# Low halves of the key/value weights on VectorE instead of GpSimd, in a decoder layer on eight cores

## The chip, the cores and the metric

The kernel runs on all eight cores of one Trainium2 chip. Each core has TensorE (PE), VectorE (DVE), ScalarE (ACT), GpSimd (POOL) and SyncE (SP), which here issues the transfers of weights. The metric is the device time of the slowest core in microseconds, the median of several runs.

## The reference

One layer of a decoder: a projection of the input x (512 positions, 1024 channels) feeds a gated convolution, a diagonal complex state-space model (SSM) and a cross-attention into 256 memory tokens. Their outputs are merged by sigmoid gates, projected and normalised; a squared-ReLU MLP with its own normalisation follows. Cut to what matters here:

```python
proj = x @ w_in                                    # gates, conv, u (SSM), q
bu = einsum(u, bbar)                               # complex, 32 groups, 64 states each
s_t = abar * s_(t-1) + bu_t                        # the scan over positions
y_s = gelu(Re(C s_t) + d * u)
k, v = split(mem @ w_kv)                           # (256 x 1024) @ (1024 x 1024)
y_c = softmax(q k^T * scale) v @ w_xattn_out
merged = g0 * y_a + g1 * glu(y_s) + g2 * y_c
x = LN(alpha * x + merged @ w_out)
x = LN(alpha * x + relu(x @ w_up + b_up)**2 @ w_down + b_down)
```

All tensors are float32.

## The kernel before

Each core computes 64 of the 512 positions; nothing is exchanged. For the SSM each core also computes the state that its positions start from, out of the preceding positions (a window of 512, in four chunks of 128), so every core runs the same program on its own window.

**Weights** come as 70 units of 1 MB (128 partitions x 2048 floats), in the order of use, through a ring of eight slots and five further rooms that other tensors leave in the course of the kernel. SyncE issues every unit in order, each as soon as the unit before it in that slot is no longer needed (`freed`, L600), and a wait of one unit holds up all later ones. Behind the key/value units the order is: units into the four slots that those leave (freed by their low halves), one into `u_room` (after `acc_used`, the end of the recurrence), one into `bu_room` (after `bu_done`), two into `x_room` (after the last product of the key/value stage), then the ring again.

**Split products.** Where the plain product isn't used, a weight half (128 x 1024) is split: ScalarE writes a rounded high half (fp32r, L760), another engine subtracts it from the raw half and gets the low half, and TensorE sums three products (`mm3`, L295 to L297). Three buffers of each kind serve in turn, so the high half i + 3 waits until TensorE is through with half i. `u1` and the four `ch` units (halves 0 to 9) get their low halves from VectorE (`split_lo`, L960), the four `kv` units (halves 10 to 17) from GpSimd (L728).

**The engines around the change.** Each engine has one order, written by hand:
- TensorE: the products of the SSM's chunk sums (L444, `m_done`), then the key/value product: eight halves of 12 matmuls each. Behind the fifth half stand the 16 matmuls of L465 (`bu`), which wait for `m_read` of the third recurrence step, since they overwrite its banks. Then gate 2, scores, convolution, and the rest.
- GpSimd: the powers of the SSM's decay (L701 to L712), the phase table (L715 to L723, needed from L1066 on), then the eight subtractions, then a copy of the decays (`mags`, L732) and small work.
- VectorE: the memory's halves (L1025 to L1034), then the state recurrence over chunk sums, three steps of eight operations of 128 x 256 (L1042 to L1053) and a last part (L1054 to L1062, `acc_used`). Then it waits for `bu_done` and goes on with the scan.
- ScalarE: the first three key/value high halves ahead of and behind the copy of `bqT` (L820 to L823), then the other five (L824).

Of the kernel before, what the change touches and what calls it, by code (L numbers as in the profile page):

```python
# [21 lines left out]
F32 = mybir.dt.float32  # L22
F32R = mybir.dt.float32r
I32 = mybir.dt.int32
ALU = mybir.AluOpType
# [50 lines left out]
SPLIT_BUFS = 3  # L76
SPLIT_UNITS = [FIRST["u1"]] + [FIRST["ch"] + i for i in range(4)] + [FIRST["kv"] + i for i in range(4)]
N_DVE_HALVES = 2 * 5
# [58 lines left out]
def build(nc, xT_in, mem_in, units_in, ssm_in, c_in, vec_in, const_in, bias_in, out):  # L137
    with ExitStack() as stack:
# [9 lines left out]
        def part(region, at, *dims):  # L148

            n = int(np.prod(dims))  # L150
            flat = region[:, at:at + n]
            if len(dims) == 1:
                return flat
            names = "abcd"[:len(dims)]
            return flat.rearrange(f"p ({' '.join(names)}) -> p {' '.join(names)}", **dict(zip(names[1:], dims[1:])))

        KS = KD // 2
# [42 lines left out]
        w_hi = [part(w_parts, i * HALF_UNIT, HALF_UNIT) for i in range(SPLIT_BUFS)]  # L200
        w_lo = [part(w_parts, (SPLIT_BUFS + i) * HALF_UNIT, HALF_UNIT) for i in range(SPLIT_BUFS)]
# [39 lines left out]
        s = namedtuple("Semaphores", SEMAPHORES)(*[stack.enter_context(nc.semaphore(n)) for n in SEMAPHORES])  # L241
# [22 lines left out]
        def raw_half(n, i):  # L264
            return places[PLACE[n]][:, i * HALF_UNIT:(i + 1) * HALF_UNIT]
# [394 lines left out]
        def _(pool):  # L660
# [62 lines left out]
            pool.memset(small[:, 40:41], 0.0).then_inc(s.phases_ready, 1)  # L723


            for i in range(N_DVE_HALVES, 2 * len(SPLIT_UNITS)):
                pool.wait_ge(s.hi_ready, i + 1)
                pool.tensor_tensor(w_lo[i % SPLIT_BUFS], raw_half(SPLIT_UNITS[i // 2], i % 2), w_hi[i % SPLIT_BUFS].bitcast(F32),  # L728
                                   ALU.subtract).then_inc(s.kv_lo, 1)

            pool.wait_ge(s.m_done, 1)
            link(pool.tensor_copy(mags, sm[:, MAG, :].unsqueeze(2).broadcast_to([P, PAIRS, OWN + 1])))  # L732
# [166 lines left out]
        def _(dve):  # L899
            links = [0]  # L900

            def link(ins):

                ins.then_inc(s.dve_chain, 1)
                links[0] += 1
                dve.wait_ge(s.dve_chain, links[0])

            def tt(dst, a, b, op):
                link(dve.tensor_tensor(dst, a, b, op))  # L909

            def sv(i):
                return sm[:, i, :]
# [41 lines left out]
            dve.tensor_tensor(ai, sv(MAG), sv(SIN), ALU.mult).then_inc(s.a_ready, 1)  # L954
            dve.wait_ge(s.a_ready, 2)

            def split_lo(first, end):
                for i in range(first, end):
                    dve.wait_ge(s.hi_ready, i + 1)
                    dve.tensor_tensor(w_lo[i % SPLIT_BUFS], raw_half(SPLIT_UNITS[i // 2], i % 2), w_hi[i % SPLIT_BUFS].bitcast(F32),  # L960
                                      ALU.subtract).then_inc(s.lo_ready, 1)


            for i in range(2):
                dve.wait_ge(s.x_hi, i + 2)
                dve.tensor_tensor(xl[:, 2 * i:2 * i + 2, :], raw_kts(FIRST["x1"], S)[:, 2 * i:2 * i + 2, :],
                                  xh[:, 2 * i:2 * i + 2, :].bitcast(F32), ALU.subtract).then_inc(s.x_lo, 1)
                split_lo(i, i + 1)
# [25 lines left out]
            for c, src in enumerate((br, bi)):  # L994
                for g in range(2):
                    h = slice(g * NST, (g + 1) * NST)
                    dve.tensor_copy(Bd[h, c, :, g, :], src[h]).then_inc(s.bd_ready, 1)

            split_lo(2, N_DVE_HALVES)


# [40 lines left out]
            for a, (fr, fi) in enumerate(((sv(A128R), sv(A128I)), (sv(A128R), sv(A128I)), (sv(A64R), sv(A64I))), start=1):  # L1042
                fr, fi = fr.unsqueeze(2).broadcast_to(dims), fi.unsqueeze(2).broadcast_to(dims)
                dve.tensor_tensor(a2, xr, fr, ALU.mult)
                dve.tensor_tensor(a3, xi, fi, ALU.mult)
                dve.tensor_tensor(a4, xr, fi, ALU.mult)
                tt(a5, xi, fr, ALU.mult)
                dve.tensor_tensor(a0, a2, a3, ALU.subtract)
                tt(a1, a5, a4, ALU.add)
                dve.tensor_tensor(a0, a0, mr[:, :, a, :], ALU.add)  # L1050
                dve.tensor_tensor(a1, a1, mi[:, :, a, :], ALU.add).then_inc(s.m_read, 1)
                dve.wait_ge(s.m_read, a)
                xr, xi = a0, a1  # L1053
            dve.tensor_tensor(a2, a0, br, ALU.mult)  # L1054
            dve.tensor_tensor(a3, a1, bi, ALU.mult)
            dve.tensor_tensor(a4, a0, bi, ALU.mult)
# [3 lines left out]
            dve.wait_ge(s.e_out, 2 * CB)  # L1060
            link(dve.tensor_reduce(turn_r[:, :, 0:1], a2, axis=AX.X, op=ALU.add))
            dve.tensor_reduce(turn_i[:, :, 0:1], a4, axis=AX.X, op=ALU.add).then_inc(s.acc_used, 1)  # L1062


            dve.wait_ge(s.bu_done, 1)
# [170 lines left out]
```

## Time and profile before

| | us |
|---|---|
| median of 3 runs | 263.75 |
| the three runs | 264.29, 262.43, 263.75 |
| span of the profiled execution, core 1 (slowest) | 263.3 |
| spans of the eight cores | 256.3 to 263.3 |
| PE busy | 226.8 (86%) |
| DVE busy | 121.9 (46%) |
| POOL busy | 96.3 (37%) |
| ACT busy | 62.4 (24%) |
| read from memory by a core | 77.22 MB |

The span is the time from the first to the last instruction on the slowest core; the profiled execution has no other time of its own here, and the median is that of runs beside it. Busy times of an engine include what it waits for within an instruction.

### The profile page before, as it was taken

The page shows a single profiled execution, that of the slowest core. Times are in us where ns is not written, and L with a number is a line of the kernel's source. Part 1 is how long each engine was busy: PE and PEld are TensorE (multiplying, and loading weights), DVE is VectorE, ACT ScalarE, POOL GpSimd, SP SyncE. Part 2 cuts the span into 40 slices and gives each one's busy share as a digit, 9 for nine tenths or more (in the row PEclk, how much of TensorE's full clock was granted, in tenths as well). Part 3 has the DMA queues.
Part 4 walks back from the last instruction along what each step waited for, and adds up shares of the span by engine and source line. Part 5 has one row for each costly group of instructions (what it writes and reads, how often), then busy time and mean ns, then how long its engine had stood idle before and what let it go on. Part 6 is the DMA issues. An engine that isn't in the chain of part 4 may idle for free.

```text
span 263.3 us, 2873 instructions; the slowest of 8 cores (256.3 to 263.3 us)
## 1 busy us (share of the span) xinstructions
PE 226.8 (86%) x1130; PEld 116.3 (44%) x1130; DVE 121.9 (46%) x204; ACT 62.4 (24%) x101; POOL 96.3 (37%) x124
## 2 busy tenths in 40 slices
PE   0299899999999309999999999997999999997681
PEld 0146787543567307888634633433333333331220
DVE  0658999409814699996994132005001022110005
ACT  1066137701029101330134430502002022100000
POOL 3134889999879997873104000000000000000000
PEclk9999999999888655888888888886788888999997
DMA  7999999999999985443989999999999999999941
GB/s 177 218 348 332 291 311 334 340 335 322 352 337 324 343 302 187 162 159 146 312 270 311 331 346 326 357 329 345 340 342 345 334 346 330 326 337 344 304 167 40
DMA packets 12142, 77.68 MB, mean 295 GB/s; under 512 B 1488, under 2 KB 1872, under 8 KB 3296
## 3 DMA queue, kind: packets, MB, share of 16 engines
q1 hardware_dynamic: 11520, 76.81, 88.3%
q10 hardware_dynamic: 608, 0.67, 1.0%
q8 instruction: 9, 0.15, 0.2%
q14 instruction: 5, 0.04, 0.1%
HBM read 77.22 MB, written 0.26 MB: 294 GB/s over the span
## 4 chain that ended last, share of the span: by engine, by line
PE 49%; POOL 26%; DMA 16%; DVE 5%; issue 3%; ACT 1%; SPq 0%; DVEq 0%
PE ps L313 29%; DMA u_room<-in_units 10%; DMA ring<-in_xT 5%; POOL tmp L671 4%; POOL tmp L674 4%; PE ps L295 4%; PE ps L296 3%; PE ps L297 3%; POOL powers L673 3%; POOL powers L672 3%; POOL powers L670 3%; POOL powers L675 2%; PE ps L288 2%; PE ps L319 2%; POOL phase_r L672 2%
## 5 line engine op out<-in xcount | busy, mean ns | idle before, releaser
L313 PE MATMUL ps<-ring,x_room 128*64 128x512 f32 x160 | 41.0, 663 | 3.8 <-DMA ring<-in_units 3.8
L295 PE MATMUL ps<-w_parts,x_parts 128*128 128x512 f32 x72 | 31.3, 434 | 12.0 <-POOL w_parts L728 10.7
L296 PE MATMUL ps<-w_parts,x_parts 128*128 128x512 f32 x72 | 30.3, 420 | 0.0
L297 PE MATMUL ps<-w_parts,x_parts 128*128 128x512 f32 x72 | 30.1, 419 | 0.0
L760 ACT ACTIVATE w_parts<-ring 128x1024 fp32r<-128x1024 f32 x19 | 20.0, 1059 | 40.3 <-PE ps L297 37.8
L313 PEld LDWEIGHTS ps<-ring,x_room 128*64 128x64 f32 x160 | 11.9, 150 | 31.3 <-issue 24.7
L1163 DVE TENSOR_SCALAR x_room<-ps,vec 128x64 f32<-128x64 f32 x16 | 4.5, 284 | 41.6 <-PE ps L288 41.2
L313 PE MATMUL ps<-ring,xo 128*64 128x512 f32 x96 | 23.5, 642 | 0.0
L295 PEld LDWEIGHTS ps<-w_parts,x_parts 128*128 128x128 f32 x72 | 14.9, 207 | 17.9 <-issue 13.3
L728 POOL TENSOR_TENSOR w_parts<-ring,w_parts 128x1024 fp32r<-128x1024 f32 x8 | 19.6, 2462 | 4.3 <-ACT w_parts L760 4.2
L1133 DVE BATCH_NORM_STATS2 small<-ps 128x6 f32<-128x512 f32 x2 | 1.4, 700 | 37.6 <-PE ps L335 25.1
L356 PE MATMUL ps<-ring 128*128 128x512 f32 x16 | 8.6, 702 | 11.5 <-DMA ring<-in_units 11.5
L297 PEld LDWEIGHTS ps<-w_parts,x_parts 128*128 128x128 f32 x72 | 15.0, 208 | 3.3
L296 PEld LDWEIGHTS ps<-w_parts,x_parts 128*128 128x128 f32 x72 | 15.0, 208 | 2.8
L760 ACT ACTIVATE x_room<-ps 128x512 f32<-128x512 f32 x13 | 7.5, 598 | 35.8 <-PE ps L313 32.9
L960 DVE TENSOR_TENSOR w_parts<-ring,w_parts 128x1024 fp32r<-128x1024 f32 x10 | 13.9, 1424 | 0.5 <-ACT w_parts L760 0.4
L313 PEld LDWEIGHTS ps<-ring,xo 128*64 128x64 f32 x96 | 7.2, 145 | 14.7 <-issue 14.7
L356 PEld LDWEIGHTS ps<-ring 128*128 128x128 f32 x16 | 3.6, 233 | 15.7 <-issue 15.7
L319 PE MATMUL ps<-biases,sel 128*64 128x512 f32 x32 | 10.0, 688 | 0.0
L866 ACT ACTIVATE small<-small 128x1 f32<-128x1 f32 x2 | 0.4, 203 | 39.3 <-DVE small L1137 39.3
L313 PE MATMUL ps<-ring,powers 128*64 128x512 f32 x32 | 9.3, 700 | 0.0
L909 DVE TENSOR_TENSOR u_room<-u_room 128x256 f32<-128x256 f32 x4 | 9.0, 2260 | 0.0
(224 smaller groups left out, 347.7 us busy)
## 6 DMA issues: line engine op xcount, KB each, us to landing
ring<-in_units SPq DMA_DIRECT2D x53, 1024.0 KB, 16.2
x_room<-in_units SPq DMA_DIRECT2D x6, 1024.0 KB, 18.6
u_room<-in_units SPq DMA_DIRECT2D x3, 1024.0 KB, 16.7
bu_room<-in_units SPq DMA_DIRECT2D x3, 1024.0 KB, 17.1
kv_room<-in_units SPq DMA_DIRECT2D x2, 1024.0 KB, 15.0
ring<-in_xT SPq DMA_DIRECT2D x2, 512.0 KB, 9.4
ring<-in_units SPq DMA_DIRECT2D x2, 512.0 KB, 12.4
ring<-in_xT SPq DMA_DIRECT2D x1, 1024.0 KB, 16.0
```

The source lines that it names most:

```text
L295: pe.matmul(dst, lhs[0], rhs[0], start=start, stop=False)
L296: pe.matmul(dst, lhs[0], rhs[1], start=False, stop=False)
L297: return pe.matmul(dst, lhs[1], rhs[0], start=False, stop=stop)
L313: last = pe.matmul(ps[h * OWN:(h + 1) * OWN, b, :], rows, w[:, h * HALF:(h + 1) * HALF], start=start, stop=stop)
L319: last = pe.matmul(ps[h * OWN:(h + 1) * OWN, b, :], sel[:, row + h, :], biases[:], start=start, stop=stop)
L356: pe.matmul(bank(U_BANK + a), x_rows[:, a * P:(a + 1) * P], w, start=kt == 0, stop=False)
L671: link(pool.tensor_tensor(t, ai, bi, ALU.mult))
L672: link(pool.tensor_tensor(dr, dr, t, ALU.subtract))
L674: link(pool.tensor_tensor(t, ai, br, ALU.mult))
L728: pool.tensor_tensor(w_lo[i % SPLIT_BUFS], raw_half(SPLIT_UNITS[i // 2], i % 2), w_hi[i % SPLIT_BUFS].bitcast(F32), ALU.subtract).then_inc ...
L760: act.activation(dst, src, ACT.Copy).then_inc(done, 1)
L960: dve.tensor_tensor(w_lo[i % SPLIT_BUFS], raw_half(SPLIT_UNITS[i // 2], i % 2), w_hi[i % SPLIT_BUFS].bitcast(F32), ALU.subtract).then_inc( ...
```

## The change

GpSimd's loop over the eight key/value halves goes away. VectorE does the same eight subtractions, by `split_lo` with another semaphore (`kv_lo`, for which TensorE and SyncE wait as before): halves 0 and 1 behind the first recurrence step, half 2 behind the second, 3 and 4 behind the third, 5 to 7 behind the end of the recurrence, ahead of the wait for `bu_done`. GpSimd's copy of the decays now follows the phase table directly.

```diff
@@ gpsimd
-            for i in range(N_DVE_HALVES, 2 * len(SPLIT_UNITS)):
-                pool.wait_ge(s.hi_ready, i + 1)
-                pool.tensor_tensor(w_lo[i % SPLIT_BUFS], raw_half(SPLIT_UNITS[i // 2], i % 2), w_hi[i % SPLIT_BUFS].bitcast(F32),
-                                   ALU.subtract).then_inc(s.kv_lo, 1)
@@ vector
-            def split_lo(first, end):
+            def split_lo(first, end, done=s.lo_ready):
                 for i in range(first, end):
                     dve.wait_ge(s.hi_ready, i + 1)
                     dve.tensor_tensor(w_lo[i % SPLIT_BUFS], raw_half(SPLIT_UNITS[i // 2], i % 2), w_hi[i % SPLIT_BUFS].bitcast(F32),
-                                      ALU.subtract).then_inc(s.lo_ready, 1)
+                                      ALU.subtract).then_inc(done, 1)
+
+            def split_kv(first, end):
+                split_lo(N_DVE_HALVES + first, N_DVE_HALVES + end, s.kv_lo)
@@ the recurrence's loop over a = 1, 2, 3
                 dve.wait_ge(s.m_read, a)
                 xr, xi = a0, a1
+                split_kv(*((0, 2), (2, 3), (3, 5))[a - 1])
@@ behind the recurrence
             dve.tensor_reduce(turn_i[:, :, 0:1], a4, axis=AX.X, op=ALU.add).then_inc(s.acc_used, 1)
+            split_kv(5, 2 * KS)
```

## Rows read from the trace of the kernel before

**Rows 1.** Page, part 2, span in 40 slices: granted TensorE clock, DMA share.

```profile
PEclk9999999999888655888888888886788888999997
DMA  7999999999999985443989999999999999999941
```

**Rows 2.** Cores: span and granted clock of each.

```profile
core 1: 263.3 us, clock 0.861
...
core 5: 259.0 us, clock 0.967
```

**Rows 3.** Chain that ended last, core 1, 86 to 99 us: start, length, what.

```profile
88.20 1.05 POOL phase_r L670
...
95.97 2.33 POOL w_parts L728
```

**Rows 4.** Engine busy by stretch, core 1.

```profile
87.00:98.40 11.40, 0.79 (x24) 0.64 (x20) 10.43 (x13) 0.00 (x0) 10.79 (x11) 0.57 0.95 324
98.40:130.00 31.60, 31.56 (x114) 25.82 (x116) 28.78 (x29) 5.30 (x5) 18.27 (x9) 0.76 0.54 181
160.00:200.00 40.00, 38.65 (x156) 14.33 (x154) 5.57 (x14) 5.76 (x10) 0.00 (x0) 0.79 1.00 338
```

**Rows 5.** Engine busy by stretch, core 4.

```profile
98.40:130.00 31.60, 31.60 (x143) 22.70 (x144) 31.22 (x28) 9.31 (x12) 16.27 (x9) 0.99 0.73 229
```

**Rows 6.** Chain that ended last, core 1, 220 to 264 us.

```profile
227.16 27.35 DMA u_room<-in_units
```

**Rows 7.** Chain that ended last, core 4, 220 to 258 us.

```profile
216.85 30.89 DMA kv_room<-in_units
```

**Rows 8.** Timeline of TensorE, core 1, around the key/value product.

```profile
98.44 0.76 PE L295 MATMUL ps<-w_parts,x_parts 128*128 128x512 f32 x1 [10.65 <-POOL w_parts L728]
...
103.57 0.43 PE L295 MATMUL ps<-w_parts,x_parts 128*128 128x512 f32 x1
...
116.17 4.37 PE L465 MATMUL ps<-bu_room 128*128 128x256 f32 x16
```

**Rows 9.** Timeline of VectorE, core 1, the state recurrence.

```profile
87.83 0.42 DVE L1044 TENSOR_TENSOR u_room<-ps,sm 128x256 f32<-128x256 f32 x1 [6.02 <-PE ps L444]
...
91.26 0.41 DVE L1051 TENSOR_TENSOR u_room<-u_room,ps 128x256 f32<-128x256 f32 x1
...
92.21 1.29 DVE L1045 TENSOR_TENSOR u_room<-u_room,sm 128x256 f32<-128x256 f32 x1
...
98.50 2.58 DVE L909 TENSOR_TENSOR u_room<-u_room 128x256 f32<-128x256 f32 x1
...
103.85 0.41 DVE L1046 TENSOR_TENSOR u_room<-u_room,sm 128x256 f32<-128x256 f32 x1
...
117.69 0.42 DVE L1062 TENSOR_REDUCE powers<-u_room 128x16 f32<-128x256 f32 x1
```

**Rows 10.** Instructions of L960 on VectorE, core 1: count, ns least/median/most.

```profile
L960 DVE TENSOR_TENSOR w_parts<-ring,w_parts x10: 1225/1409/1676, 25.7 to 46.7; 128x1024 fp32r<-128x1024 f32 x10
```

**Rows 11.** Timeline of VectorE and GpSimd, core 1, 59 to 70 us.

```profile
63.12 2.01 DVE L909 TENSOR_TENSOR uo_room<-uo_room 128x256 f32<-128x256 f32 x1
...
62.88 1.97 POOL L673 TENSOR_TENSOR powers<-powers 128x1008 f32<-128x1008 f32 x1
```

**Rows 12.** Timeline of ScalarE, core 1, with its DMA queue.

```profile
84.34 2.00 ACT L760 ACTIVATE w_parts<-ring 128x1024 fp32r<-128x1024 f32 x2
103.78 1.06 ACT L760 ACTIVATE w_parts<-ring 128x1024 fp32r<-128x1024 f32 x1 [17.44 <-PE ps L297]
...
130.03 0.37 ACTq L826 DMA_DIRECT2D split_room<-in_c  x1
```

**Rows 13.** Timeline of ScalarE and VectorE, core 4.

```profile
122.57 0.37 ACTq L826 DMA_DIRECT2D split_room<-in_c  x1
...
84.40 0.42 DVE L1044 TENSOR_TENSOR u_room<-ps,sm 128x256 f32<-128x256 f32 x1 [4.91 <-PE ps L444]
```

**Rows 14.** SyncE's DMA issues, core 1.

```profile
119.89 0.33 SPq L651 DMA_DIRECT2D ring<-in_units  x1
```

## The prediction

> **What bounds the kernel now.** I read the spans of the cores first, then the page's slices, then the stretches, and last the chain of waits and the timelines. The slowest core is core 1, at 263.3 us; core 5 needs 259.0 us at a higher granted clock [rows 2]. Every time below is of core 1 unless another is named.
>
> The DMA digits of the page are what to look at: 9 nearly everywhere, and 5, 4, 4, 3 in the 16th to 19th slice, 98.7 to 125 us; behind these they are back at 8 or 9 [rows 1]. The stretches give the amounts: DMA is busy 0.95 of 87.0 to 98.4 us, 0.54 of 98.4 to 130.0 us and 1.00 of 160 to 200 us [rows 4]. So the weights are read without a pause except around the key/value product. The chain of waits that ended last closes with a transfer issued at 227.16 us that lands 27.35 us later, at 254.5 us; only small work follows [rows 6]. TensorE looks full (38.65 of 40.00 us) [rows 4], but the last thing it waits for is this transfer. The tail is a fixed queue of bytes behind the moment at which the stream runs again without gaps.
>
> Two cores support that. Core 1 ends its key/value product at 130.03 us [rows 12] and its last transfer lands at 254.5 us: 124.5 us. Core 4 ends the product at 122.57 us [rows 13] and has its last landing at 216.85 + 30.89 = 247.74 us [rows 7]: 125.2 us. Their granted clocks in the stretch are 0.76 and 0.99 [rows 4, 5], yet what follows has one length. A microsecond taken from the end of the key/value product should be a microsecond of the kernel.
>
> What holds that product up is in the chain of waits: GpSimd works through its phase table (steps such as 1.05 us at 88.20), and only then, at 95.97 us, makes the first low half, in 2.33 us [rows 3]. TensorE starts at 98.44 us after 10.65 us of idleness, released by just that [rows 8]. ScalarE had two further high halves under way at 84.34 us [rows 12], so high halves, raw weights and memory parts are all there.
>
> **Part 1, the first low half.** VectorE gets its recurrence input at 87.83 us. Its first step ends with the instruction at 91.26 us, 0.41 us long, so at 91.7 us [rows 9]. The moved subtraction has the form of the ten that VectorE makes already: 1225 ns at the least, 1409 median, 1676 at most, the latter beside GpSimd work [rows 10]. Unhindered it would end at 92.9 us; beside a GpSimd step in progress it first waits. How much: the 256-element operations of VectorE are 0.41 us alone and 1.29 us beside the phase steps [rows 9], and at 63.12 us one takes 2.01 us beside a GpSimd operation of 1.97 us [rows 11]. So a VectorE operation with two operands in SBUF waits out the GpSimd one. The step running at 91.7 us ends about 0.3 us later, so I take 93.2 us, and 93.3 us for the first matmul: 98.44 - 93.3 = 5.1 us earlier.
>
> The Trainium skill, "SBUF — State Buffer", section "Who interferes with whom", says that a VectorE instruction with two SBUF inputs and a GpSimd one that reads SBUF exclude each other for a whole instruction; by the trace they do (2.01 beside 1.97 us). The Trainium skill, "Perfetto Trace Analysis", section "Optimizing Scalar/DVE Operations", speaks against the change: with VectorE saturated, work belongs elsewhere, and moves between these two engines might not help. By that rule the 5.1 us would come back as lateness of VectorE.
>
> **Part 2, whether VectorE keeps up.** VectorE is busy for 28.78 of the 31.60 us of the product [rows 4], but much of that is waiting inside instructions: 2.58 us at 98.50 beside a GpSimd subtraction against 0.41 us at 103.85, when GpSimd rests [rows 9]. The change removes those subtractions. Then a recurrence step costs its own time: the first took 91.7 - 87.8 = 3.9 us with one stretched operation (0.9 us too much), so 3.0 us.
>
> TensorE needs (116.17 - 103.57)/48 = 0.2625 us a matmul, 3.15 us a half of 12; the first half, at the lower clock (a mean of 0.57 granted in the stretch before [rows 4]), takes 103.57 - 98.44 = 5.13 us [rows 8]. VectorE, from 93.2 us:
> - second low half: it shares turns with GpSimd's remaining three phase steps; 1.2 us without a wait, 2.2 with a whole step. About 95.1 us.
> - second recurrence step: two stretched operations until GpSimd ends near 97.5 us and its copy of the decays (which no longer stands behind the subtractions) near 98.6 us. 3.0 us plus about 2.4: 100.5 us. Third low half: 101.7 us.
> - third step 3.0 us, fourth low half 1.2: 106.0 us. Fifth: 107.2 us.
>
> TensorE: first half 93.3 to 98.4, second to 101.6, third to 104.9. The fourth waits until 106.1: a new stall of 1.2 us. Fourth and fifth half to 112.4; the matmuls of L465 as before (116.17 to about 120.4, 4.2 us [rows 8]) to 116.6. The rest of the recurrence, some 3.2 us, and three subtractions would be through at 114 us: the last waits for ScalarE's last high half, 1.06 us [rows 12] behind the fifth product half, 113.5, plus 1.2 = 114.7 us, still ahead of its use. Three halves at 3.15 end at 126.1 us. Against 130.03: 3.9 us earlier. The start gives 5.1, VectorE takes back 1.2.
>
> Bounds: if GpSimd's phases hardly hinder (1.23 us for each subtraction), the fourth half comes at 104.9 and 4.9 us are left; if each subtraction waits out a phase step (2.2 us) and the copy costs another, it comes at 106.6 and 3.4 are left. The clock gives nothing in itself: with the first half at 3.15 us, TensorE only waits sooner for VectorE.
>
> **Part 3, the queues.** SyncE's transfers go out in order, each when its room is free. Of the four key/value units the last is freed now when GpSimd is through with it: 119.89 us [rows 14]. It will be freed at 114.7; the three others 2 to 5 us earlier too. The recurrence room follows (VectorE is through at 110 instead of 118.1 us [rows 9]), the room behind L465 4 us earlier, and the two that wait for the whole product at 126.1. None goes out later, and the queue is filled from then on as before. GpSimd's wait for the end of the product and ScalarE's transfer of C at 130.03 us shift as well. Behind VectorE's new waits stand only its own recurrence and the reading of L465, which comes later. This costs nothing; if VectorE were 2 us later than worked out, L465 would still cover the end of the recurrence.
>
> **The sum.** 263.3 - 3.9 = 259.4 us span. The median of the three runs, 263.75, stands 0.45 us above the profiled span: 259.8 us. Faster cores gain less: at full clock the two halves before the stall take about 2.5 us each (3.15 x 0.8, the digit 8 of core 1 against full speed [rows 1]), so TensorE reaches the fourth half 1.3 us sooner, the stall is 2.5 us and the gain 2.6 us. Core 4 gets its recurrence input at 84.40 us [rows 13], in the same relation to the product. Core 5 would be at 256.4 us and core 1 remains the slowest.
>
> **The rivals.**
> A, hidden anyway: the transfers end when the memory has given all bytes, whatever the product does: 263.7 us. For it: the DMA share of 1.00 after 160 us. Against it: 0.54 over 31.6 us is some 14 us without transfer, and the equal 124.5 and 125.2 us.
> B, partial: VectorE comes some 2 us later at the fourth half than worked out, from waits per instruction between recurrence and subtraction, or some gap opens later in the stream: 261.5 us.
> C, slower: VectorE is the bound. If its operations stay as long without GpSimd's subtractions, the recurrence behind its first step lasts as before from 91.7 to 117.69 + 0.42 = 118.1 us, 26.4 us [rows 9], and eight subtractions at the 2.4 us that GpSimd needs for one [rows 3] lie between: 91.7 + 26.4 + 19.2 = 137.3 us for the last, 140.5 us for the product's end, 10.5 us late, 274.2 us in all. It decides from the point where VectorE loses more than 5.1 us to TensorE in total. Against it: 0.41 us at 103.85 [rows 9], in a pause of GpSimd. For it: VectorE has no idle time in the stretch. This is what the rule of the Trainium skill on a saturated VectorE amounts to.
> D, more: the first subtractions cost nothing extra: 258.8 us, inside the forecast.
>
> **How the numbers follow.** A change of about 1% (2.6 us) is what a measurement of this kernel can tell from none. Forecast with D 0.75, A 0.09, B 0.11, C 0.05. Most of B lies near the bound and half of it counts as faster. Faster by over 1%: 0.80; within 1%: 0.15; slower: 0.05. The range: 4.9 us of gain and 1 us of scatter (the three runs span 1.9 us) give 257.9; upward the bound of 3.4 gives 260.4 and B with scatter 262.0. Predicted: 259.8 us.
>
> **What would show it.** First matmul of the product 5.6 us, not 10.65, behind the end of the previous matmuls; subtractions of 1.2 us on VectorE, the first two up to 2.2; recurrence operations of 0.41 us from about 99 us on; a wait of TensorE for VectorE ahead of the fourth half; the end of the product near 126; the last landing 124 to 125 us behind it. Wrong it would be if the product ended early and the landing didn't follow (A), or if long operations remained with GpSimd idle (C). A lower clock on more cores would also hide the gain.

## The result, and the profile after

The changed kernel took 259.78 us (median of 4 runs, 258.91 to 261.0), the kernel before 264.02 us beside it (4 runs, 262.43 to 266.19). The ratio is 0.989, with a 95% interval of 0.985 to 0.993: faster by 1.1%, some 3 us (the medians of all runs are 4.2 us apart). Ratios leave out the runs in which one die was disturbed. Two further measurements (e1 and e9 below) gave 0.984 [0.979, 0.988] and 0.987 [0.980, 0.993]. The predicted 259.8 us is met. The path to it wasn't the one predicted, as the traces show.

The spans and clocks of the cores, to be read against [rows 2]:

```profile
core 1: 255.0 us, clock 0.959
...
core 3: 257.7 us, clock 0.978
...
core 5: 257.3 us, clock 0.958
```

The slowest core is now core 3, with a granted clock of 0.978. The slowest before was core 1, at 0.861. So comparing the two slowest cores mixes the change with the clock. What follows is of core 3 unless another is named.

The DMA and clock slices of the page (against [rows 1]), then busy time by stretch, with the columns of [rows 4]:

```profile
PEclk9999999999999959999999999999999999999996
DMA  6999999999999997359999999999999999999941
```

```profile
87.00:98.40 11.40, 6.66 (x20) 5.33 (x21) 11.26 (x13) 1.06 (x1) 9.82 (x9) 0.70 0.99 337
98.40:130.00 31.60, 29.39 (x134) 20.13 (x134) 29.53 (x39) 8.50 (x11) 0.95 (x1) 1.00 0.74 236
160.00:200.00 40.00, 34.80 (x161) 11.87 (x159) 7.14 (x21) 5.00 (x14) 0.00 (x0) 1.00 1.00 335
```

The pit in the DMA digits is narrower: 7, 3, 5 instead of 5, 4, 4, 3. From 98.4 to 130.0 us DMA is busy for 0.74 of the time; core 4 of before, at a like clock, had 0.73 [rows 5], but 0.91 in the stretch ahead of it where there is now 0.99:

```profile
87.00:98.40 11.40, 3.38 (x8) 2.74 (x9) 11.26 (x11) 0.00 (x0) 11.03 (x9) 0.59 0.91 311
```

The chain of waits still closes with a transfer, as in [rows 6, 7]:

```profile
220.47 28.48 DMA u_room<-in_units
```

It lands at 248.95 us. TensorE's waits around the product (timeline of TensorE, against [rows 8]) and VectorE's work between (against [rows 9]):

```profile
91.74 0.77 PE L295 MATMUL ps<-w_parts,x_parts 128*128 128x512 f32 x1 [6.02 <-DVE w_parts L956]
100.66 0.50 PE L295 MATMUL ps<-w_parts,x_parts 128*128 128x512 f32 x1 [1.08 <-DVE w_parts L956]
104.84 0.50 PE L295 MATMUL ps<-w_parts,x_parts 128*128 128x512 f32 x1 [1.12 <-DVE w_parts L956]
```

```profile
90.21 3.40 DVE L956 TENSOR_TENSOR w_parts<-ring,w_parts 128x1024 fp32r<-128x1024 f32 x2
93.53 1.29 DVE L1043 TENSOR_TENSOR u_room<-u_room,sm 128x256 f32<-128x256 f32 x1
...
98.14 0.42 DVE L905 TENSOR_TENSOR u_room<-u_room 128x256 f32<-128x256 f32 x1
...
99.38 1.23 DVE L956 TENSOR_TENSOR w_parts<-ring,w_parts 128x1024 fp32r<-128x1024 f32 x1
```

GpSimd's phase steps beside the two low halves:

```profile
90.58 1.94 POOL L673 TENSOR_TENSOR phase_i<-phase_r,phase_i 128x512 f32<-128x512 f32 x1
92.60 1.94 POOL L674 TENSOR_TENSOR tmp<-phase_i,phase_r 128x512 f32<-128x512 f32 x1
```

The idleness ahead of the product fell from 10.65 to 6.02 us. The first two low halves took 3.40 us together, 1.7 each; the third, with GpSimd at rest, 1.23. Recurrence operations are 1.29 us beside GpSimd and 0.42 without it. TensorE waits for VectorE ahead of the third and of the fourth half. SyncE's issues (against [rows 14]; the first is the slot that the last low half gives free, the two x_room transfers mark the product's end):

```profile
113.00 0.33 SPq L651 DMA_DIRECT2D ring<-in_units  x1
113.38 0.43 SPq L651 DMA_DIRECT2D u_room<-in_units  x1
114.11 0.33 SPq L651 DMA_DIRECT2D bu_room<-in_units  x1
122.31 0.87 SPq L651 DMA_DIRECT2D x_room<-in_units  x2
```

Since the cores differ, the table has for each kernel the mean over its eight cores: of the start of the recurrence, of the end of the last low half, of the product's end, of the time in which DMA idled up to 130 us (the stretches from 0 to 87 and 87 to 130 us, each times one less its DMA share), and of two landings. "Landing in the chain" is the end of the last transfer in the chain of waits that ended last; the prediction and the expectations count by it. On most cores it is a `u_room` transfer with two more behind it, on some an earlier one, so it isn't one point of the queue. The landing of the last weight transfer of all is, and the last column uses it. A dash stands where the chain of some cores ends without a transfer. All in us, worked out from one profile per kernel:

| kernel | recurrence starts | last low half | product's end | DMA idle to 130 | landing in the chain | last landing of all | the last less idle |
|---|---|---|---|---|---|---|---|
| before | 85.3 | 115.7 | 124.6 | 14.1 | 249.6 | 251.1 | 237.0 |
| changed | 85.1 | 112.8 | 122.2 | 10.3 | 247.3 | 248.6 | 238.3 |
| e1, changed | 84.8 | 112.3 | 121.6 | 9.9 | 245.4 | 247.3 | 237.4 |
| e2 | 85.2 | 112.1 | 119.1 | 9.5 | 246.9 | 248.2 | 238.7 |
| e3 | 86.1 | 108.0 | 119.9 | 5.7 | 242.7 | 244.0 | 238.3 |
| e4 | 84.2 | 112.2 | 121.6 | 19.2 | 253.9 | 255.2 | 236.0 |
| e5 | 83.2 | 108.4 | 117.8 | 8.9 | 241.4 | 242.6 | 233.7 |
| e6 | 85.2 | 104.0 | 121.2 | 10.7 | 243.7 | 245.0 | 234.3 |
| e7 | 83.0 | 110.3 | 125.4 | 15.5 | 247.8 | 249.1 | 233.6 |
| e8 | 83.2 | 111.3 | 117.9 | 11.1 | 243.1 | 245.4 | 234.3 |
| e9, changed | 84.4 | 112.3 | 122.6 | 11.9 | 244.4 | 246.7 | 234.8 |
| e10 | 84.0 | 108.2 | 118.2 | 12.3 | - | 245.1 | 232.8 |
| e11 | 85.2 | 102.0 | 112.0 | 6.8 | - | 240.6 | 233.8 |
| e12, as e11 | 86.0 | 103.3 | 112.6 | 7.3 | - | 241.5 | 234.2 |

In the first two rows the last landing came 2.5 us sooner, the last low half 2.9, the product's end 2.4, and DMA idled 3.8 us less.

### The profile page after: what moved, and what is told of

Same layout as the page of the kernel before. It is cut to its first block, busy times and chain, and to the rows that moved or that the text cites. A ratio compares the mean times of both kernels' runs of the same rounds, so it can differ in the third digit from the quotient of the medians.

```text
span 257.7 us, 2876 instructions; the slowest of 8 cores (254.7 to 257.7 us)
## 1 busy us (share of the span) xinstructions
PE 207.3 (80%) x1130; PEld 106.1 (41%) x1130; DVE 118.0 (46%) x212; ACT 62.1 (24%) x101; POOL 79.0 (31%) x116
## 4 chain that ended last, share of the span: by engine, by line
PE 46%; DMA 29%; DVE 20%; ACT 2%; issue 2%; DVEq 0%; SPq 0%; ACTq 0%
PE ps L313 19%; DMA x_room<-in_units 13%; DMA u_room<-in_units 11%; DVE w_parts L956 6%; DMA ring<-in_units 4%; PE ps L356 4%; PE ps L295 3%; PE ps L297 3%; PE ps L296 3%; PE ps L288 3%; PE ps L413 3%; PE ps L319 2%; PE ps L444 2%; PE ps L465 1%; DVE u_room L905 1%
## 5 line engine op out<-in xcount | busy, mean ns | idle before, releaser
L313 PE MATMUL ps<-ring,x_room 128*64 128x512 f32 x160 | 37.6, 600 | 13.9 <-DMA ring<-in_units 13.9
L295 PE MATMUL ps<-w_parts,x_parts 128*128 128x512 f32 x72 | 30.7, 427 | 8.6 <-DVE w_parts L956 8.6
L756 ACT ACTIVATE w_parts<-ring 128x1024 fp32r<-128x1024 f32 x19 | 20.0, 1059 | 38.2 <-PE ps L297 33.8
L296 PE MATMUL ps<-w_parts,x_parts 128*128 128x512 f32 x72 | 28.9, 402 | 0.0
L297 PE MATMUL ps<-w_parts,x_parts 128*128 128x512 f32 x72 | 28.8, 400 | 0.0
L956 DVE TENSOR_TENSOR w_parts<-ring,w_parts 128x1024 fp32r<-128x1024 f32 x18 | 25.7, 1465 | 2.5 <-ACT w_parts L756 2.3
L313 PEld LDWEIGHTS ps<-ring,x_room 128*64 128x64 f32 x160 | 10.5, 136 | 39.3 <-issue 19.6
L313 PE MATMUL ps<-ring,xo 128*64 128x512 f32 x96 | 21.3, 593 | 0.0
L295 PEld LDWEIGHTS ps<-w_parts,x_parts 128*128 128x128 f32 x72 | 14.0, 195 | 14.8 <-issue 6.4
L356 PE MATMUL ps<-ring 128*128 128x512 f32 x16 | 9.9, 786 | 12.2 <-DMA ring<-in_units 12.2
L297 PEld LDWEIGHTS ps<-w_parts,x_parts 128*128 128x128 f32 x72 | 14.0, 194 | 3.2
L296 PEld LDWEIGHTS ps<-w_parts,x_parts 128*128 128x128 f32 x72 | 14.1, 196 | 2.9 <-issue 0.2
L356 PEld LDWEIGHTS ps<-ring 128*128 128x128 f32 x16 | 4.0, 260 | 17.2 <-issue 17.2
L313 PE MATMUL ps<-x_room 128*64 128x512 f32 x32 | 7.7, 601 | 2.9 <-DMA x_room<-in_units 2.9
L319 PE MATMUL ps<-biases,sel 128*64 128x512 f32 x32 | 8.7, 608 | 0.0
L673 POOL TENSOR_TENSOR powers<-powers 128x16 f32<-128x16 f32 (+6 forms) x7 | 7.6, 1092 | 0.5
```

The costliest lines, as they stand in the source:

```text
L295: pe.matmul(dst, lhs[0], rhs[0], start=start, stop=False)
L296: pe.matmul(dst, lhs[0], rhs[1], start=False, stop=False)
L297: return pe.matmul(dst, lhs[1], rhs[0], start=False, stop=stop)
L313: last = pe.matmul(ps[h * OWN:(h + 1) * OWN, b, :], rows, w[:, h * HALF:(h + 1) * HALF], start=start, stop=stop)
L319: last = pe.matmul(ps[h * OWN:(h + 1) * OWN, b, :], sel[:, row + h, :], biases[:], start=start, stop=stop)
L356: pe.matmul(bank(U_BANK + a), x_rows[:, a * P:(a + 1) * P], w, start=kt == 0, stop=False)
```

## The experiments

Kernels from e1 to e4 ran on one chip, e5 to e8 on a second, e9 to e11 on that second chip some 37 minutes later, e12 on a third, each group beside the kernel before, whose medians were 262.46, 260.24, 262.58 and 263.63 us. Ratios are to those, with 95% intervals. Times of different groups aren't compared, and ratios of different groups only with care: the changed kernel itself came out at 0.989, 0.984 and 0.987.

**e1, the changed kernel again.**

> The changed kernel itself, once more in five rounds beside the kernel before, for the granted clocks of all cores. Theory 1, the gain is the shorter key/value stage: it holds whatever clock the slowest core has. In the two first profiles the product ends 36.0 to 38.6 us behind the start of the recurrence in the changed kernel, and 37.2 to 40.2 us on cores 2 to 7 of the kernel before, so like compared with like gains only 1 to 2 us; the kernel before lies at 261 to 262 us where no core stands at 0.86, and the changed one at 259.8 us: ratio 0.990 to 0.995. Theory 2, the slowest core of the kernel before has a granted clock of 0.86 every time and that of the changed kernel never: ratio 0.984 to 0.988, about 4 us, with the clocks saying so in every run.

Measured: ratio 0.984 [0.979, 0.988], median 258.87 us. Theory 2 gave the ratio, but its reason falls: in the first run of the kernel before, every core had 0.95 to 0.97 and it took 262.35 us; a run of the changed kernel with two cores at 0.87 took 258.69. The kernel before isn't tied to a low clock. So theory 1 is left, with too small a size: about 4 us, not 1 to 2.

**e2, the subtractions behind the first two steps.**

```diff
-                split_kv(*((0, 2), (2, 3), (3, 5))[a - 1])
+                split_kv(*((0, 3), (3, 5), (5, 5))[a - 1])
```

> The changed kernel with its subtractions placed otherwise: three behind the first recurrence step, two behind the second, none behind the third, the other three at the end as they are. It tests the step 'VectorE takes back 1.2 us at the fourth half' (2.5 us at full clock), which shows in the changed kernel as waits of TensorE of 0.8 to 3.6 us ahead of the third and 1.1 us ahead of the fourth half. Theory 1, these waits are time of the kernel: both go, the product ends 2.2 to 3 us sooner behind the start of the recurrence (33.5 to 34.5 us), and the kernel is 2 to 3 us faster than the changed one, 257.2 us. Theory 2, VectorE is bound by its amount of work: the waits move to the fourth and fifth half and the product ends where it did, 259.8 us. Theory 3, the stream of weights is not held up by the product any more: the product ends sooner, the last landing doesn't, 259.8 us.

Measured: 0.985 [0.981, 0.989], as the changed kernel. The product ended 33.9 us behind the recurrence's start (119.1 - 85.2), 2.9 us sooner than in e1 (36.8), and the last landing did not follow: 248.2 against 247.3 us. That is theory 3, and speaks against theory 1. Of the waits ahead of the third half nothing was left; ahead of the fourth 0.3 to 2.0 us stayed on four cores. The last low half came as late as in e1, 112.1 us, since the last part of the recurrence still stood in front of it.

**e3, three low halves ahead of the chunk sums.**

```diff
+            split_kv(0, 3)
             dve.wait_ge(s.m_done, 1)
...
-                split_kv(*((0, 2), (2, 3), (3, 5))[a - 1])
+                split_kv(*((3, 5), (5, 6), (6, 8))[a - 1])
...
-            split_kv(5, 2 * KS)
```

> The changed kernel, but VectorE makes the first three low halves before it waits for the chunk sums, while it is idle for 5 to 6 us and their high halves exist; two more follow the first recurrence step, one the second, two the third, none the end. TensorE should find three halves ready when the chunk sums are done, so that the 5 to 6 us of idleness ahead of the product and the low clock of its first half go. Theory 1, the product's end sets the stream: it ends 28 to 30 us behind the start of the recurrence instead of 36 to 38, the last landing follows, and the kernel comes to 250 to 253 us. Theory 3, the stream is already nearly full: DMA's idle time between 98 and 130 us is only some 8 us in the changed kernel, 1 to 3 us of it can be had: 257 to 259 us. Theory 4, VectorE is bound by its amount of work: the idleness moves to later halves, product end at best 3 us sooner, 257 us.

Measured: 0.972 [0.966, 0.978], 256.06 us, the quickest of e1 to e4. TensorE started with no wait, yet the product ended only 33.8 us behind the recurrence's start, not 28 to 30: it idled later, ahead of L465, for the recurrence's third step. DMA idled 5.7 us instead of 9.9, and the last landing came 3.3 us sooner than in e1. Theory 4 named the product's end rightly; the time lies between theory 1's and theory 3's, nearer to theory 3's.

**e4, the slots given away later.**

```diff
-                    sp.wait_ge(s.lo_ready if i <= N_DVE_HALVES else s.kv_lo, i if i <= N_DVE_HALVES else i - N_DVE_HALVES)
+                    sp.wait_ge(s.lo_ready if i <= N_DVE_HALVES else s.half_used, i)
```

> The changed kernel, but SyncE gives the slots of the four key/value units away only when TensorE is through with both halves of a unit, not when its low halves exist; the product itself isn't touched. Slots come 3 to 9 us later each, the last at the product's end (122 us instead of 113 us). It tells apart what the stream waits for. Theory 1 in its strict form, the tail hangs on the product's end alone (the two rooms that wait for it): no change, 259.8 us. Theory 1 in its wide form, what counts is the total time in which DMA has nothing to do, by whatever it is held: three or four units stand behind the last slot, DMA idles 6 to 9 us longer, and the kernel comes to 266 to 269 us.

Measured: 1.019 [1.014, 1.023], 267.44 us. The product ended where it did in e1 (121.6 us), and the kernel lost 8.6 us against it. This decides between the two forms, for the wide one: DMA idled 9.3 us longer, the last landing came 7.9 us later. The stretch from 87 to 130 us on core 4, e1 first, then e4:

```profile
87.00:130.00 43.00, 36.10 (x176) 25.97 (x174) 39.95 (x53) 8.60 (x12) 11.31 (x11) 0.92 0.78 255
```

```profile
87.00:130.00 43.00, 37.12 (x152) 26.55 (x154) 40.75 (x49) 9.48 (x12) 11.49 (x11) 0.88 0.57 190
```

TensorE's and VectorE's busy times are within about 1 us of each other; the DMA share is 0.78 and 0.57.

**e5, e2 with the last three low halves ahead of the recurrence's end.**

```diff
-                split_kv(*((0, 2), (2, 3), (3, 5))[a - 1])
+                split_kv(*((0, 3), (3, 5), (5, 8))[a - 1])
...
-            split_kv(5, 2 * KS)
```

> The kernel of e2 (three subtractions behind the first step, two behind the second), with the last three ahead of the last part of the recurrence instead of behind it. The product isn't held up by either, so its end should stay (33.1 to 35.2 us behind the start of the recurrence in e2), but the last low half, with which the last key/value slot is given away, should exist 2 to 2.7 us sooner (about 109.7 instead of 112.3 us). Theory 5, the stream hangs on the last low half: the last landing was 133 to 135 us behind it in the kernel before, the changed one, e2 and e3, although the product's ends lay differently; so it comes 2 to 2.5 us sooner than in e2 and the kernel to 256.5 us. Theory 1 in its strict form, the product's end: 258.9 us as e2.

Measured: 0.978 [0.975, 0.981], 254.87 us, against 0.985 [0.981, 0.989] of e2 on the other chip. Here and for e6 to e8 the expected times are of e1's chip, where the kernel before takes 2.2 us more; at the ratio of 0.978 that is 256.6 us, as theory 5 has it. The product ended 34.6 us behind the recurrence's start, about as in e2, and the last low half 25.2 us behind it instead of 26.9. SyncE's issues on core 4 of e2, then of e5:

```profile
110.10 2.60 SPq L651 DMA_DIRECT2D ring<-in_units  x2
112.75 0.43 SPq L651 DMA_DIRECT2D u_room<-in_units  x1
...
119.20 1.08 SPq L651 DMA_DIRECT2D x_room<-in_units  x2
```

```profile
108.31 0.33 SPq L651 DMA_DIRECT2D ring<-in_units  x1
111.35 0.33 SPq L651 DMA_DIRECT2D u_room<-in_units  x1
...
117.61 0.81 SPq L651 DMA_DIRECT2D x_room<-in_units  x2
```

Since e2 and e5 ran on two chips, the clean comparison is with e8, of e5's own group. The recurrence starts at 83.2 us in both and the product ends at 117.8 and 117.9 us, but e5 has its last low half 2.9 us sooner, lets DMA idle 2.2 us less, lands its last transfer 2.8 us sooner, and has 0.978 [0.975, 0.981] against 0.990 [0.986, 0.994]. A reordering that leaves the product's end alone thus gave some 3 us. Here theory 5 was right; e6 shows that its wording wasn't general.

**e6, e3 with the last three behind the second step.** The edit is that of e3 with `((3, 5), (5, 8), (8, 8))`.

> The kernel of e3 (three low halves ahead of the chunk sums), with the last three behind the second recurrence step, none later. The last low half should exist about 2.5 to 3.5 us sooner (105 instead of 108.5 us), while the third step and with it the matmuls of L465 come as late as in e3 or 1 to 2 us later, so that the product ends no sooner. Theory 5, the last low half: 253 to 254 us. Theory 1, the product's end: 256 to 257 us. Where the two rooms that wait for the product's end get their turn more than about 11 us behind the last slot, a gap opens there and eats part of the gain: 255 us.

Measured: 0.986 [0.982, 0.991], 256.65 us, worse than e5 of its group and than e3's ratio, though its last low half was the earliest so far, 104.0 us (18.8 us behind the recurrence's start; e3: 21.9). On e1's chip this ratio would be 258.9 us, later than either theory; the last sentence of the expectation named the mechanism and not its size. The third step moved back behind three subtractions, and L465 and the product's end behind it:

```profile
105.22 5.48 PE L465 MATMUL ps<-bu_room 128*128 128x256 f32 x16 [9.39 <-DVE u_room L1051]
```

TensorE idled 9.39 us there (timeline of core 4). The two rooms that wait for the product's end came 17.2 us behind the last low half, too long for the three units between, so a second gap opened: DMA idled 10.7 us, against 5.7 in e3. The landing in the chain came 139.7 us behind the last low half, not 133 to 135.

**e7, only the first two moved.**

```diff
-                split_kv(*((0, 2), (2, 3), (3, 5))[a - 1])
+                split_kv(*((0, 2), (2, 2), (2, 2))[a - 1])
...
+            pool.wait_ge(s.kv_lo, 2)
+            for i in range(N_DVE_HALVES + 2, 2 * len(SPLIT_UNITS)):
+                pool.wait_ge(s.hi_ready, i + 1)
+                pool.tensor_tensor(w_lo[i % SPLIT_BUFS], raw_half(SPLIT_UNITS[i // 2], i % 2), w_hi[i % SPLIT_BUFS].bitcast(F32),
+                                   ALU.subtract).then_inc(s.kv_lo, 1)
...
-            split_kv(5, 2 * KS)
```

> Only the first two subtractions are VectorE's, behind the first recurrence step; GpSimd makes the other six, after its phase table, as in the kernel before. It is the change's first part alone: TensorE starts as early as in the changed kernel (5 to 6 us of idleness). Theory 6, the quicker subtraction matters for the whole stage: GpSimd starts the third at about 96 us, needs 2.4 to 2.5 us for each, six of them end at 111.5 to 113.5 us where nothing else holds them, and the last waits for the fifth product half as well; the recurrence is stretched by them again, which delays the matmuls of L465. Last low half 113 to 114 us: 1 us later than in the changed kernel, 260 us. Theory 7, the start is all: as the changed kernel, 258.9 us.

Measured: 1.007 [1.004, 1.010], 262.3 us: 0.7% slower than the kernel before. Theory 6 has the direction, and it came out worse than it said; theory 7 falls. TensorE starts after some 5 us of idleness, as in the changed kernel, and all that this gains is lost. The timelines of VectorE and TensorE on core 4:

```profile
96.65 2.48 DVE L1053 TENSOR_TENSOR u_room<-u_room 128x256 f32<-128x256 f32 x1
99.06 2.61 DVE L911 TENSOR_TENSOR u_room<-u_room 128x256 f32<-128x256 f32 x1
```

```profile
98.90 0.50 PE L295 MATMUL ps<-w_parts,x_parts 128*128 128x512 f32 x1 [1.88 <-POOL w_parts L730]
111.21 3.72 PE L465 MATMUL ps<-bu_room 128*128 128x256 f32 x16 [2.22 <-DVE u_room L1056]
```

GpSimd's six subtractions stretch the recurrence to 2.6 us an operation, as before [rows 9], and since VectorE gave 3.20 us to its two, the third step came late enough to hold L465 up for 2.22 us. Core 4 is a mild case: on six of the eight cores TensorE idles 6.7 to 7.2 us there. DMA idled 15.5 us.

**e8, the phase table's last doubling held back.**

```diff
             while m < OWN:
+                if 2 * m == OWN:
+                    pool.wait_ge(s.m_read, CHUNKS - 1)
```

> The changed kernel, with GpSimd's last doubling of the phase table (six operations of 128 x 512) held back until VectorE is through with the third recurrence step. It takes GpSimd out of the stretch in which VectorE makes the first low halves and the second step. Theory 8, the two engines exclude each other for whole operations: the first two subtractions take 1.2 us each instead of 1.7, the second step 3.0 us instead of 5.8, TensorE's waits ahead of the third and fourth half shrink from 0.8 to 3.6 and 1.1 us to under 0.5 us, and the product ends 2 to 3 us sooner. The same six operations then stretch VectorE's last part and the last three subtractions, so the last low half comes only 0 to 2 us sooner: 257 to 259 us. Theory 9, the long operations are VectorE's own: nothing shortens.

Measured: 0.990 [0.986, 0.994], 258.10 us, which on e1's chip would be 259.9, beyond the 257 to 259 expected. In its mechanism this is theory 8, not theory 9. VectorE's timeline on core 4, to be held against the one of the changed kernel above:

```profile
85.44 2.36 DVE L958 TENSOR_TENSOR w_parts<-ring,w_parts 128x1024 fp32r<-128x1024 f32 x2
87.72 0.42 DVE L1045 TENSOR_TENSOR u_room<-u_room,sm 128x256 f32<-128x256 f32 x1
```

The pair takes 2.36 us instead of 3.40, the operation behind it 0.42 instead of 1.29, the whole second step 3.0 us (87.72 to 90.76) instead of 5.9 (93.53 to 99.38). The product ended 34.7 us behind the recurrence's start, the last low half 28.1, which is no sooner than in e1 (27.5); so the kernel gained nothing over the changed one. TensorE's waits ahead of the third and fourth half are gone, but a new one of 1.0 to 2.2 us stands ahead of the sixth on every core, behind the stretched last part of the recurrence, which theory 8 didn't have.

**e9, the changed kernel for the third time.**

> The changed kernel beside the two that follow, on the same chip. Ratio to the kernel before 0.984 to 0.990, as in the two measurements so far (0.989 and 0.984).

Measured: 0.987 [0.980, 0.993], as expected.

**e10, e5 with the phase table held back.**

> The order of e5 (three subtractions behind the first step, two behind the second, three behind the third) with GpSimd's last doubling of the phase table held back as in e8. The account by DMA's idle time: last landing = about 233 us (that of ten profiles less their idle time) + 2.5 us idle before 87 us + the idle time from 87 to 130 us. e5 idles 6.2 us there, most of it before the slots of the second to fourth key/value unit come free. Here these come 1 to 2 us sooner each (no operation of VectorE is stretched before the third step is done): 4.5 to 5.5 us idle, 0.5 to 1.5 us faster than e5, ratio 0.972 to 0.977. If the phase table, now ready only at about 107 us, delays the reading of L465 past the product's end, gate 2 waits and the gain is lost: 0.978 to 0.985.

Measured: 0.986 [0.982, 0.991]: no better than the changed kernel, and behind the 0.978 of e5. The issues on core 4:

```profile
104.81 4.29 SPq L651 DMA_DIRECT2D ring<-in_units  x2
116.51 0.33 SPq L651 DMA_DIRECT2D u_room<-in_units  x1
116.88 0.43 SPq L651 DMA_DIRECT2D bu_room<-in_units  x1
117.72 2.01 SPq L651 DMA_DIRECT2D x_room<-in_units  x2
```

The last slot is given away by 109 us, but `u_room`, which waits for the recurrence's end, 7 us later: that end is now the part that GpSimd stretches. DMA idled 9.9 us between 87 and 130 us, not 4.5 to 5.5. The expectation had looked at the phase table's own reader and had missed the room. That isn't all of it. On core 4, the slowest here at 258.0 us, the chain of waits from 137 us on runs mainly through TensorE, whose granted clock is 0.81 from 200 to 245 us; the last transfer lands at 246.97 us, 11.0 us ahead of the end where 7.5 is usual. e5 was profiled at 0.96 to 0.97. How much the room and how much the clock cost wasn't separated.

**e11 and e12, three ahead and the table held back.** The edits of e3 and e8, with `((3, 4), (4, 6), (6, 8))` behind the steps.

> Three low halves ahead of the chunk sums, one behind the first step, two behind the second, two behind the third, and GpSimd's last doubling held back. What cost e3 and e6 their gain was 9.4 us of TensorE's idleness ahead of L465, since the third step came late beside GpSimd; here the third step should end at about 13 us behind the start of the recurrence instead of 22, and the product 25 to 27 us behind it (36 to 38 in the changed kernel). DMA's idle time between 87 and 130 us should fall to 0 to 2 us: last landing 236 to 239 us, ratio to the kernel before 0.955 to 0.965. If it stays at 0.97 although the product ends at 110 us, the stream was already full and the rest of the idle time isn't to be had this way.

Measured: 254.4 and 252.31 us in the two runs that the rule for ratios keeps, against 262.2 us of the kernel before: 0.966, without an interval, a little outside the 0.955 to 0.965 expected. All seven runs lie between 252.31 and 262.72 us, with a median of 259.76. The product ended 26.8 us behind the recurrence's start, as expected; DMA idled 4.2 us from 87 to 130 us, more than the 0 to 2 expected, and the last landing came at 240.6 us, not 236 to 239. In the profile, at a clock of 0.86 to 0.89, the chain that ended last closes with a transfer on core 2 alone. On core 0:

```profile
210.89 8.56 PE ps L313 x32
219.46 0.68 PE ps L288 x4
220.14 24.31 PE ps L313 x92
244.45 1.08 PE ps L335 x8
```

Here TensorE is the bound of the tail; its granted clock on core 0 is 0.81 from 200 to 245 us.

> The kernel of e11 once more, in another allotment of chip time: in the profile of e11 the granted clock lay at 0.86 to 0.89 on every core, and the chain that ended last ran through TensorE and no longer through a transfer. Two cases. Where the cores are granted 0.96 to 0.98, TensorE's share of the tail is shorter than the stream's: the last landing sets the end and the ratio to the kernel before is 0.955 to 0.965. Where the grant is 0.86 again, TensorE itself is the bound behind about 120 us, the remaining gain of the stream isn't seen, and the ratio is 0.970 to 0.985.

Measured, on the third chip: 0.967 [0.957, 0.977], the lowest ratio here, though not clear of e3's 0.972 [0.966, 0.978], and about 3% quicker than the kernel before; the runs in it took 251.25 to 253.36 us (all eight: median 256.19). Each of these runs has cores at 0.86 to 0.89, so the expectation's second case, 0.970 to 0.985, came out somewhat better than written. Its profile has both cases side by side: cores 0 and 1, granted 0.97 and 1.00 from 200 to 245 us, close their chain with a transfer; cores 2 to 5, granted 0.81 there, close it through TensorE.

## Why the prediction was right in its number, and where it was wrong

1. **What holds the first half up: right.** GpSimd's subtraction ended TensorE's wait of 10.65 us; VectorE ends it after 6.02 us on core 3 and 4.97 to 6.17 on the eight, against the 5.6 predicted.

2. **VectorE waits out GpSimd's operations: right, and shown by e8.** The pair of low halves took 3.40 us, predicted 95.1 - 91.7 = 3.4; GpSimd was through at 97.3 us, predicted 98.6 for a stage that began 2 us later; with GpSimd held back the pair takes 2.36. The two engines take turns by whole operations: each of GpSimd's two steps beside the pair lasts 1.94 us instead of about 1.1, and VectorE's next operation ends at 94.82 us, 0.28 us behind the end of the second. The rule of the Trainium skill ("SBUF — State Buffer", "Who interferes with whom") agrees with these rows. The rule of the Trainium skill on a saturated VectorE ("Perfetto Trace Analysis", "Optimizing Scalar/DVE Operations") doesn't decide here. Much of VectorE's busy time had been waiting: on core 1 of the kernel before it was busy from 98.50 to 118.11 us with 19 operations, for which 8 us would do at 0.42 us each (an estimate).

3. **"VectorE takes back 1.2 us" (2.5 us at full clock): about right in sum, wrong in place.** The waits were 1.08 us ahead of the third half and 1.12 ahead of the fourth on core 3, and 2.0 to 3.6 us in all over the eight cores. I had worked out a wait for the fourth alone; on four cores there is one for the third alone.

4. **"The tail is a fixed queue of bytes behind the product's end": this step failed.** I had read it off cores 1 and 4, 124.5 and 125.2 us. Those are landings of different transfers: core 1's is in `u_room`, core 4's an earlier one in `kv_room`. Core 4's landing in the same place of the queue, at 248.83 us, is 126.3 us behind the product. Taken to the last landing of all, the eight cores of the kernel before have 124.3 to 128.2 us behind the product's end, and 134.2 to 136.3 us behind the last low half, which is the more even of the two. e2 ended the product 2.9 us sooner and gained nothing; e4 left it alone and lost 8.6 us; e5 and e8 end it at the same time and differ by 1.2%. What holds over the fourteen profiles of the table is the sum: the last landing less DMA's idle time up to 130 us is 236.0 to 238.7 us in the six profiles before e5 and 232.8 to 234.8 in the eight from e5 on, while the idle time runs from 5.7 to 19.2 us. So the account is good to some 3 us within a group, no better. The first half of that sentence, a fixed amount of transfer, was right; the event at which it starts isn't one event. It is whichever waits in SyncE's order leave DMA empty: a key/value slot, `u_room`, or the product's end (e4, e10, e6).

5. **The terms of the sum.** The product's end was to come 3.9 us sooner on the slowest core. The means over cores moved by 2.4 us; it is the 2.6 us worked out for cores at full clock that fits. The 3.9 us rest on the slowest core being the one with the low clock before and after ("core 1 remains the slowest"). It wasn't: the slowest now is core 3 at 0.978, and in e1 the kernel before took 262.35 us with no core under 0.95. The stream's onset moved by more than the product's end, 2.9 us by the last low half and 3.8 by DMA's idle time, and that is how the kernel still gained 3 to 4 us. The 0.45 us between span and time was wrong too. In every execution of e1 to e12 the time is 1.7 to 1.9 us above the longest span, so the profiled execution of the kernel before took some 265.1 us, 1.4 us more than its median. The span came out at 257.7 us where 259.4 was forecast, and time above span at 1.8 where 0.45 was; the two cancel. That 259.78 meets 259.8 to the tenth is luck: an error in the size (3.9 for 2.4) and one in the mechanism offset each other in part.

6. **The queues: right that none goes out later, and worth more than I said.** I had booked them at nothing beside the product's end. By point 4 the earlier issues are the gain.

7. **The rivals.** A ("hidden anyway") and C (slower) didn't occur. But C's mechanism is real in e6 and e7: VectorE's third step holds TensorE ahead of L465, and the earlier start of the product is used up there. The change stayed clear of it because the move also took GpSimd's 2.3 us operations away. Whether e6's 9.39 us could be had back by another order of the same work was tried only with the phase table held back (e11, e12).

What stays open: why the last column of the table differs between groups for one and the same kernel (238.3 and 237.4 us, then 234.8 in e9), and how much of the ratio's scatter, 0.984 to 0.989 for one kernel, is the clock. No run isolates either.

## What to carry to other kernels

Where a stream of transfers is full except for one stage, add up the time in which DMA idles there and ask of each queued transfer, in issue order, which semaphore lets it go. Every one of these waits that leaves DMA empty adds to the end, and it needn't be the wait for the end of the computation. A stage in which engine A is busy all the time may have much room, if its operations are long only beside engine B: look for the same operation where B rests. And moving only a part of the work can be worse than none: two subtractions moved cost 0.7%, eight gained 1.1 to 1.6%.

## What the runs showed of the hardware that wasn't expected

- The mean granted clock of TensorE in a whole execution of the kernel before was 0.95 to 0.97 on all eight cores in one run of e1's group and 0.81 to 0.87 on all eight in one of e9's; in e1 a run of the changed kernel with two cores at 0.87 was as quick as its others (258.69 us). There the stream set the end, and the lower clock hardly showed; in e11, with the stream ahead, TensorE at 0.81 becomes the bound.
- A VectorE subtraction of 128 x 1024 takes 1.23 us alone, 1.7 beside GpSimd operations of 128 x 512, and these then take 1.94 instead of about 1.1 us: both sides wait.
